# Hybrid decoder step on 8 cores: the last w_down units partly in plain fp32, the last split unit finished bank by bank, the last gate earlier

### What does this kernel compute?

```python
def decoder_layer(x, st, ..., w_out, w_gate_up, w_down, lead, chunk):
    ...
    u = rmsnorm(x, norm_pre_ffn)
    g, up = _split_cols(jnp.einsum('btd,df->btf', u, w_gate_up), (D_FF, D_FF))   # D_MODEL 2048, D_FF 5632
    f = jnp.einsum('btf,fd->btd', jax.nn.silu(g) * up, w_down)
    x = x + rmsnorm(f, norm_post_ffn)
    return x, new_st
```

### Which lines change?

Of the last group's four units, U-3 and U-1 are no longer split: TensorE multiplies the raw floats with the unsplit hidden values `fh`, one fp32 matmul for each 512 columns. U-2 stays split and is multiplied last, after U-1, with a semaphore step for each bank; `to_channels` of banks 0 and 1 is put behind banks 2 and 3 of U-2. Before, U-1 was split in four parts and multiplied last. The gate steps of the last group go from the loop round of U-9, behind ScalarE's split of U-5, to the round of U-12, ahead of its split of U-8; on VectorE likewise ahead of the low part of U-8.

```diff
-HIDDEN_AT = {i + (2 if g == FG - 1 else 1): g for i, g in HIDDEN_AFTER.items()}
+HIDDEN_AT = {i + (-1 if g == FG - 1 else 1): g for i, g in HIDDEN_AFTER.items()}
...
-HI_COUNT = {u: u + 1 for u in range(UNITS)}
-HI_AT = {u: u % HI_SLOTS for u in range(UNITS)}
-HI_BEFORE = {u: u - HI_SLOTS if u >= HI_SLOTS else -1 for u in range(UNITS)}
+PLAIN = (UNITS - 3, UNITS - 1)
+SPLIT = [u for u in range(UNITS) if u not in PLAIN]
+HI_COUNT = {u: n + 1 for n, u in enumerate(SPLIT)}
+HI_AT = {u: n % HI_SLOTS for n, u in enumerate(SPLIT)}
+HI_BEFORE = {u: SPLIT[n - HI_SLOTS] if n >= HI_SLOTS else -1 for n, u in enumerate(SPLIT)}
...
+        e_bank = Steps(sem("e_bank"), "b0 b1 b2 b3")
...
                 for n in (0, 2):
-                    if rows_at:
-                        act.wait_ge(unit_done, UNITS + n)
-                    else:
-                        need(act, (o_bank, 0, f"b{n}"))
+                    need(act, (e_bank if rows_at else o_bank, 0, f"b{n}"))
...
-                if u + HI_AHEAD < UNITS:
+                if u + HI_AHEAD in HI_COUNT and HIDDEN_AT.get(i) != FG - 1:
                     split_hi(act, u + HI_AHEAD)
                 if i in HIDDEN_AT:
...
                     s("hi", h_st[:, gg % 2, :, 0:OWN], fh[:, :, :], ACT.Copy, (f_dve, gg, "h"))
+                    if gg == FG - 1:
+                        split_hi(act, u + HI_AHEAD)
...
-            for i, (kind, g, j) in enumerate(FF_ORDER):
+            def plain_part(u, n, j):
+
+                return mm(psum[0:OWN, 4 + n, :], fh[:, j, :], raw[RAW_AT[u]][:, 512 * n:512 * n + 512], False, False)
+
+            for i, (kind, g, j) in enumerate(FF_ORDER[:-2]):
                 u = U_FF + i
-                pe.wait_ge(*lo_of(u))
+                if u not in PLAIN:
+                    pe.wait_ge(*lo_of(u))
...
+                elif u in PLAIN:
+                    need(pe, (f_dve, g, "h"))
+                    pe.wait_ge(*arrival(u, 0))
+                    for n in range(4):
+                        ins = plain_part(u, n, j)
                 else:
                     if j == 0:
                         need(pe, (f_dve, g, "lo"))
                     for n in range(4):
-                        if n and u == UNITS - 1:
-
-                            ins.then_inc(unit_done, 1)
-                            lo, count = lo_of(u)
-                            pe.wait_ge(lo, count + n)
-                        ins = own_tokens(4 + n, h_st[:, g % 2, j, :], OWN, u, 512 * n, g == 0 and j == 0, g == FG - 1 and j == 3)
+                        ins = own_tokens(4 + n, h_st[:, g % 2, j, :], OWN, u, 512 * n, g == 0 and j == 0, False)
...
             for n in range(4):
+                pe.wait_ge(*arrival(UNITS - 1, n))
+                plain_part(UNITS - 1, n, 3)
+            pe.wait_ge(*lo_of(UNITS - 2))
+            for n in range(4):
+                own_tokens(4 + n, h_st[:, (FG - 1) % 2, 2, :], OWN, UNITS - 2, 512 * n, False, True).then_inc(*e_bank.step(f"b{n}"))
+                if n >= 2:
+                    to_channels(n - 2, 0, e_pe, e_act, e_dve)
+            for n in (2, 3):
                 to_channels(n, 0, e_pe, e_act, e_dve)
             mean_square(2, e_pe, e_dve)
...
-                if u + HI_AHEAD < UNITS:
+                if u + HI_AHEAD in HI_COUNT:
                     split_lo(dve, u + HI_AHEAD)
 
             e = runner(e_dve, 0)
             for n in (1, 3):
-                dve.wait_ge(unit_done, UNITS + n)
+                need(dve, (e_bank, 0, f"b{n}"))
```

### What does the profiler show before the change?

The page is one execution under the profiler, slowest core; times in us unless marked ns, Lnnn a source line. Parts: engine busy times, 40 slices in busy tenths (PEclk is TensorE's granted clock), DMA queues, the critical chain, the costliest instruction groups (busy, mean ns, idle before and its releaser), DMA issues.

```text
span 933.4 us, 12261 instructions; the slowest of 8 cores (918.0 to 933.4 us)
## 1 busy us (share of the span) xinstructions
PE 821.2 (88%) x4564; PEld 593.5 (64%) x4564; DVE 688.3 (74%) x971; ACT 559.9 (60%) x745; POOL 33.5 (4%) x97
## 2 busy tenths in 40 slices
PE   4899999999999999999988778999877887876686
PEld 3698888888888888888865544555444443443444
DVE  4787667767676777767678497989787778877686
ACT  5555455545545555554557385877666666666664
POOL 1001010100101010010100000000000000000000
PEclk9897999999999999999989798999989879999797
DMA  8973346344534634453399899999999999999991
GB/s 262 334 231 136 137 145 216 115 156 160 192 137 135 217 124 147 170 187 141 123 308 344 288 326 339 343 340 334 336 341 335 334 343 341 332 337 336 341 344 69
DMA packets 33931, 230.46 MB, mean 247 GB/s; under 512 B 4400, under 2 KB 4784, under 8 KB 6736
## 3 DMA queue, kind: packets, MB, share of 16 engines
q1 hardware_dynamic: 32752, 226.86, 71.7%
q0 software_dynamic: 832, 2.18, 0.7%
q10 hardware_dynamic: 288, 0.63, 0.3%
HBM read 227.19 MB, written 2.47 MB: 246 GB/s over the span
## 4 chain that ended last, share of the span: by engine, by line
PE 57%; DMA 23%; DVE 11%; ACT 5%; issue 3%; SPq 1%; ACTq 0%; DVEq 0%
PE psum L845 33%; DMA raw<-in_w_down 18%; PE psum L849 9%; DVE wlo L447 8%; PE psum L851 7%; PE psum L850 7%; DMA raw<-in_w_gate_up 4%; ACT whi L441 2%; DMA raw<-in_w_in 2%; ACT sg L609 1%; ACT fe L609 1%; DVE wlo L454 0%; DVE wlo_states L447 0%; PE psum L970 0%; DVE zw L1191 0%
## 5 line engine op out<-in xcount | busy, mean ns | idle before, releaser
L441 ACT ACTIVATE whi<-raw 128x2048 fp32r<-128x2048 f32 (+1 forms) x197 | 367.9, 1882 | 158.4 <-PE psum L845 49.7
L447 DVE TENSOR_TENSOR wlo<-raw,whi 128x2048 fp32r<-128x2048 f32 (+1 forms) x126 | 277.8, 2236 | 42.6 <-ACT whi L441 42.4
L845 PE MATMUL psum<-whi,u 128*100 128x512 f32 x352 | 149.3, 424 | 52.8 <-DVE wlo L447 30.7
L454 DVE TENSOR_TENSOR wlo<-raw,whi 128x1024 fp32r<-128x1024 f32 x142 | 169.5, 1217 | 7.8 <-ACT whi L441 7.7
L849 PE MATMUL psum<-u_hl,whi 128*128 128x276 f32 x512 | 164.9, 322 | 0.0
L851 PE MATMUL psum<-u_hl,wlo 128*128 128x276 f32 x512 | 152.5, 298 | 0.0
L850 PE MATMUL psum<-u_hl,whi 128*128 128x276 f32 x512 | 152.0, 297 | 0.0
L845 PEld LDWEIGHTS psum<-whi,u 128*100 128x100 f32 x352 | 60.9, 173 | 119.2 <-DVE wlo L447 70.3
L845 PE MATMUL psum<-wlo,u 128*36 128x512 f32 x304 | 125.2, 412 | 0.0
L849 PEld LDWEIGHTS psum<-u_hl,whi 128*128 128x128 f32 x512 | 100.2, 196 | 8.4 <-issue 4.6
L850 PEld LDWEIGHTS psum<-u_hl,whi 128*128 128x128 f32 x512 | 100.7, 197 | 0.5
(11 more groups left out here) (265 smaller groups left out, 1034.9 us busy)
## 6 DMA issues: line engine op xcount, KB each, us to landing
raw<-in_w_gate_up SPq DMA_DIRECT2D x76, 1024.0 KB, 31.4
raw<-in_w_in SPq DMA_DIRECT2D x64, 1024.0 KB, 6.2
raw<-in_w_down SPq DMA_DIRECT2D x37, 1024.0 KB, 32.2
raw<-in_w_out SPq DMA_DIRECT2D x16, 1024.0 KB, 12.9
raw_states<-in_w_gate_up SPq DMA_DIRECT2D x12, 1024.0 KB, 32.2
raw_states<-in_w_down SPq DMA_DIRECT2D x6, 1024.0 KB, 33.4
x_t<-in_x_t SPq DMA_DIRECT2D x4, 552.0 KB, 10.8
states<-in_states SPq DMA_DIRECT2D x1, 1028.0 KB, 24.3
```

The costliest lines, as they stand in the source:

```text
L441: act.activation(whi[HI_AT[u]][:, a:b], raw[RAW_AT[u]][:, a:b], ACT.Copy).then_inc(hi_done, 1)
L447: eng.tensor_tensor(wlo[RAW_AT[u]][:, a:b], raw[RAW_AT[u]][:, a:b], whi[HI_AT[u]][:, a:b].bitcast(F32), ALU.subtract).then_inc(lo_done, 1)
L454: ins = dve.tensor_tensor(wlo[RAW_AT[u]][:, at], raw[RAW_AT[u]][:, at], whi[HI_AT[u]][:, at].bitcast(F32), ALU.subtract)
L845: return pe.matmul(out, a, b, start=start, stop=stop, skip_group_check=True)
```

### How long did it take before?

| | |
|---|---|
| time, median of 3 runs | 961.24 us (926.61 to 975.7) |
| time of the profiled execution | 935.22 us |
| its span on the slowest core | 933.4 us |
| spans of the 8 cores | 918.0 to 933.4 us |
| TensorE busy (share of the span) | 821.2 us (88%) |
| VectorE busy | 688.3 us (74%) |
| ScalarE busy | 559.9 us (60%) |
| HBM read | 227.19 MB |

### What was expected?

The end was taken as set by VectorE's splits, then TensorE: from 915.4 us, 1.9 + 6.2 + 1.9 + 3.9 gives 929.3 against 926.9 us, 2.4 later; with 935.22 us, about 937.5 us, range 923 to 966 us.

### Faster or slower?

Slower: a run takes 0.69% more time than it did.

| | before | after |
|---|---|---|
| time, median | 943.92 us (4 runs) | 932.60 us (4 runs, 932.46 to 933.00) |
| time of the profiled execution | 935.22 us | 933.00 us |
| its span on the slowest core | 933.4 us | 931.2 us |
| spans of the 8 cores | 918.0 to 933.4 us | 917.7 to 931.2 us |

The ratio of after to before is 1.0069, 95% interval 1.0041 to 1.0097: slower, by less than 2%. The median of before includes disturbed runs of 961 and 976 us, which the ratio leaves out.

The account below looks back on a forecast made before the run.

Parts of the forecast that it names:

- The early gate stalls on U-9, and TensorE idles 4.8 us ahead of U-8: Last group's gate, moved ahead of U-8's split: `hi` waits for U-9, so TensorE idles some 4.8 us, where it had no wait.
- Then VectorE paces TensorE up to U-4: Behind the gate: five low parts of 2.29 us on VectorE bring U-4 at about 915.4 us, a microsecond later than before.
- A plain unit takes 3.1 us: On TensorE: 0.77 us for 512 columns as an estimate, 3.1 us for a plain unit against 1.9 us for a split one.
- The order of the banks and moves saves little: At the end on TensorE: the new order of banks and moves saves little, since TensorE had no gap there.
- The lower clock may last through the plain units, to 946 us: Strongest way to slower: longer idle time leaves TensorE at 0.63 us against 0.39 a matmul; slower by over 2% had 0.07.
- No change that counts: Whole kernel: 2.4 us later at the end, about 937.5 us against 935.22 us; within 2% had a chance of 0.86.
- 937.5 us, range 923 to 966: Time of the whole kernel, from the profiled execution of 935.22 us; the range allows for earlier runs from 926.61 to 975.7 us.

### Why was the prediction wrong: the plain units were priced too low, and 2 to 3 us were taken for nothing?

**The main cause.** (U-1 is the last unit of weights, U-9 the ninth from the end; the stretch spoken of runs from the end of U-9's last matmul to the end of a core's span, as the median of the eight cores.) The plain fp32 units lengthen a stretch in which TensorE alone sets the end. In the profile after, TensorE works without a gap from 900.76 us to the end of the moves to channels at 924.7 us, and the two plain units take 6.99 us of that, 3.5 us each, where a split unit takes 8 matmuls at a step of 0.23 us, 1.9 us. With the gate put back and the plain units kept, the stretch from U-9 to the end took 34.9 us against 34.6 and 35.1 us in two profiles of the changed kernel and 31.4 us before; with the gate moved alone it took 31.7 us. The kernel with the gate moved alone is the closest partner of the changed kernel: both have the same wait of 4.54 us ahead of U-8 and about as many matmuls at the lower clock behind it, and they differ by 2.9 us. So the loss comes with the plain units and not with the gate. No run changed the order of the banks by itself; the sum below bounds what it is worth.

**The sum, step by step**, on the slowest cores, from the end of U-9 to the end of the moves:

| | before, us | after, us |
|---|---|---|
| waits ahead of units | 1.26 + 3.25 = 4.5 | 4.5 |
| seven units ahead of the last one | 15.1 (seven split) | 11.4 (five split) + 7.0 (two plain) |
| last unit with the moves | 5.7 | 5.6 |
| together | 25.4 | 28.5 |

- *The early gate stalls on U-9, and TensorE idles 4.8 us ahead of U-8.* Right: it idled 4.54 us, released by the low part of U-8, which stood behind `hi`, the gate's write into the buffer that U-9 reads. In the trace ScalarE waited 4.22 us for TensorE at that step. The prediction's sum has the old waits gone in exchange, and that was right too.
- *Then VectorE paces TensorE up to U-4.* Wrong in its reason, near in its time, and so in part luck. TensorE had no wait behind 900.76 us; the matmuls of U-8 and the first two of U-7 ran at the lower clock, 1.2 GHz (0.63 us each; the granted clock between 896 and 904 us, idle time included, was 0.64), and kept TensorE behind VectorE. U-4 ended 15.9 us behind U-9 (912.13 - 896.23), where 15.8 had been forecast. Where the clock did not fall, VectorE does set the pace: with a third buffer for the split hidden values, so that `hi` need not wait for U-9, the granted clock of core 0 was 1.00 from U-8 to U-4 and these five units began 2.20 us apart, the step of its low parts. Five such steps are 11.0 us, and the changed kernel took 11.4 us, so the lower clock cost it some 0.4 us (an estimate).
- *A plain unit takes 3.1 us.* This step failed: it is the term that was mis-sized. A plain unit took 3.5 us, 0.87 us for 512 columns against the estimate of 0.77. That is 0.8 us for two units; with it the sum's 2.4 us become 3.2, where the table above has 3.1.
- *The order of the banks and moves saves little.* Right: from the start of the last unit to the end of the moves 5.7 us before (921.18 to 926.92) and 5.6 us after (919.12 to 924.71).
- *The lower clock may last through the plain units, to 946 us.* This did not come: the granted clock was 1.00 from 912 to 920 us, and the two plain units took 6.99 us on all eight cores.
- *No change that counts.* This conclusion failed with the term. The sum said 2.4 us slower, the traces 3.2 to 3.7, and the runs a ratio of 1.0069 with an interval clear of 1. The sum pointed the right way, and its 0.26% was then called nothing. The interval of the first comparison reaches 0.28% to either side, so a shift of 0.26% would have stood at its edge; the one that came is clear of it.
- *937.5 us, range 923 to 966.* That 932.60 us lies inside is luck, and no support for the sum: it started from one execution of 935.22 us, which lies above all seventeen runs of the kernel before that the repeated comparison counts (924.1 to 932.5 us; there the changed kernel was timed again beside more runs of the kernel before).

**Why the price came out too low.** The estimate came from four plain matmuls of 276 columns near the start of the kernel before, read from 27.75 us up to the start of the next matmul at 29.41, 1.66 us. That was a lower bound, since the record of the four lasts 2.02 us. The rows that follow show by how much:

```profile
29.85 0.39 PE L845 MATMUL psum<-wlo,u_own 128*39 128x512 f32 x1
30.08 0.40 PE L845 MATMUL psum<-whi,u_own 128*78 128x512 f32 x1
```

The matmul that started at 29.41 us held TensorE for 0.44 us, where the next took 0.23; the 0.21 us between belong in the main to the plain ones. In the trace their eight records start 0.233 us apart, 1.86 us in all. Read so, the same rows give 0.86 us for 512 columns as an estimate, close to the 0.87 measured. The Trainium skill, FP8 and Floating Point Precision, TensorE Precision Notes, says that a true fp32 matmul takes four passes through the array. The trace agrees nearly: four steps of 0.23 us are 0.93 us, and 0.87 us was measured. A split pair needs two such steps, since the high weights meet both parts of the tokens in one matmul.

**What stays open.** The stretch explains 3.2 to 3.7 us, 0.35% to 0.4%; that is within the interval of the repeated comparison (0.26% to 1.13%) and a little under that of the first (0.41% to 0.97%). Whether the rest of the 0.69% is real was not settled. In the repeated comparison much of it hangs on one run: of the seven of the changed kernel that it counts, six average 933.3 us, 0.42% above the 929.4 us of the seventeen of the kernel before, and the seventh took 944.0 us. What else there is stays open: in the profiles the end of the weight stream moves by more than the rest from core to core, and the diff leaves the loads of the weights alone.

**Where the expected gain of the change went.** It takes two splits away from VectorE, and VectorE's last low part does end early, at 911.7 us, 7.4 us before TensorE needs it. That time was not on the path. The early gate does remove the old wait ahead of U-5, but its write into a buffer that U-9 still reads turns it into a new wait of the same length. With a third buffer for the split hidden values, and plain units, the stretch came back to 32.2 us and the ratio to 1.0005; with the third buffer and all units split the stretch was 30.2 us in the one trace taken of it, 1.2 us under the kernel before.

### What carries over to other kernels?

Work that is moved from a split on two engines to a plain fp32 matmul is paid on TensorE, so look first at which engine works without a gap up to the end: relief for one that is already early was worth nothing here. A step that is moved up in an in-order list takes its waits along, and everything behind it then waits as well; see which buffer it writes and who still reads it. Where the spans of the cores spread by more than the change can be worth, time a stretch that starts at an event which both programs share. A time read up to the start of the next instruction on a pipelined engine can be too short; look at what that next instruction took as well.

### What did the runs show of the hardware?

- A plain fp32 matmul of 512 columns with 36 stationary columns took 0.87 us, 3.8 times the step of 0.23 us between fp32r matmuls of the same width, both at the full clock (granted 1.00). The profile records it as two matmuls (16 records for 8).
- The wait of 4.54 us ahead of U-8 was the same to 0.01 us on all eight cores of the three profiles that had it (the changed kernel twice, and the kernel before with the gate moved alone): it is a chain of ScalarE and VectorE steps behind one event, with no DMA in it.
